# Convolutions and shifts beside the first projection, three preparation stages in one, masks beside attention, and norms with squares added on VectorE

### What does this kernel compute?

```python
h = rmsnorm(x, norm_gain); proj = h @ w_in
qkv = silu(causal_depthwise_conv(qkv, conv_w))          # delta rule: 4 taps, 768 channels
beta = sigmoid(b_logit); g = -exp(a_log) * softplus(a_logit + dt_bias)
v = layernorm(gelu(v), ln_gain, ln_bias)                # spatial gating, per group
s = gelu(u) * (tril(w_s) @ v + b_s) * silu(z)
rw = rw + mu * (shift_prev(rw) - rw)                    # time mix, 896 channels
w_log = ... w0 + tanh(wd) @ w_up;  a = sigmoid(a0 + ad @ a_up)
kc, vc = gelu(blocks @ w1) @ w2                         # sparse attention: compressed keys, values
o = gates of three attentions: compressed, selected, window
x = x + sum(sigmoid(merge_i) * (ys_i @ w_branch_i)) @ w_out
# then rms_norm, two layers: attention, gates, out, rms_norm, feed-forward
```

### What was edited?

- `rms`: all eight squares go to buffers of their own; VectorE adds them one after another, and TensorE multiplies by the ones once. With `ahead` (the first normalisation and the one before each conditioned layer's projections), the four pieces of the next weight chunk are split in the same stage.
- `vector_and_second`: the low part of row k is issued on VectorE behind the scaling of row k + 2, instead of after all eight rows. Three kinds of stage use it (first projection, projections of queries and keys, feed-forward).
- `first_projection`: the six convolutions with their SiLU, and the seven shifts, run between the tiles.
- `preparations`: compression, tables, spatial gating, the gates of the time mix and of the delta rule are one stage, before the attention. Its loads are issued by ScalarE and SP.
- `masks` run on GpSimd in the attention's block; the turns of the sparse attention's output move to the end of the operands, where also one buffer (`gu`) now shares that of another (`kp`).

```diff
     def rms(...):
-                for k in range(ND):
-                    if k >= 2:
-                        act.wait_ge(*self.mm_done.at(k - 1))
-                    act.activation(sq[:, k % 2, :], self.xT[:, k, :], ACT.Square).then_inc(*self.act_ready.one())
+                for k in range(ND):
+                    act.activation(sq[:, k, :], self.xT[:, k, :], ACT.Square).then_inc(*self.act_ready.step(("square", k)))
+                for _ in range(pieces):
+                    self.w.split_hi(act)
...
-                for k in range(ND):
-                    pe.wait_ge(*self.act_ready.at(k + 1))
-                    pe.matmul(self.bank[0][:], self.ones[:], sq[:, k % 2, :], start=k == 0,
-                              stop=k == ND - 1).then_inc(*self.mm_done.one())
+                pe.wait_ge(*self.dve_ready.after("total"))
+                pe.matmul(self.bank[0][:], self.ones[:], total, start=True, stop=True).then_inc(*self.mm_done.one())
...
+                for k in range(2, ND):
+                    seq(ins)
+                    dve.wait_ge(*self.act_ready.after(("square", k)))
+                    ins = dve.tensor_tensor(total, total, sq[:, k, :], ALU.add)
+                ins.then_inc(*self.dve_ready.step("total"))
+                for _ in range(pieces // 2):
+                    self.w.split_lo(dve)
                 dve.wait_ge(...)
                 dve.tensor_scalar(rs, self.bank[0][:], 1.0 / D, EPS, ALU.mult, ALU.add)
+                for _ in range(pieces - pieces // 2):
+                    self.w.split_lo(dve)
+    def vector_and_second(self, dve, second):
+        for k in range(ND + 2):
+            if k < ND:
+                self.vector_row(dve, k)
+            if k >= 2:
+                second(k - 2)
     def first_projection(self):
+        convolved, shifted = {6 + c: c for c in range(6)}, {12 + c: c for c in range(7)}
...
+                    if t - 2 in convolved:
+                        c = convolved[t - 2]
+                        act.wait_ge(*self.mixed_dve.after(("conv", c)))
+                        act.activation(qkvT[:, c, 3:], acc[:, c % 2, :], ACT.Silu)
...
-                norm.vector(dve)
-                while self.w.next_lo < self.w.pieces_until(("p1", "qkv"), 0):
-                    self.w.split_lo(dve)
-                for k in range(ND):
+                norm.vector_and_second(dve, second)
...
                     if self.w.next_lo < self.w.pieces_until(("p1", name), place[t] + 1):
                         self.w.split_lo(dve)
+                    if t - 1 in convolved:
+                        convolve(convolved[t - 1])
+                    if t - 1 in shifted:
+                        shift(shifted[t - 1])
     def preparations(self):      # one block; VectorE's order is:
+                # posT, blocks (4), low, g0, mean, centred, sq, var, 12 tables, seen,
+                gates(0)
+                gates(1)
+                # wT, normed (3), g (4), gated (4), kc, vc, y (2)
     def operands(self):
+                for c in range(2):
+                    for i in range(NT):
+                        ins = pe.transpose(self.bank[4 + c][:, i * P:(i + 1) * P], self.y_nsa[:, i, c * P:(c + 1) * P],
+                                           self.ident[:])
+                act.activation(self.ysT[:, 6:8, :].rearrange("p c t -> p (c t)"), two(4), ACT.Copy)
     def build(self):
-        self.rms("rms1", col("norm_gain"))
+        self.rms("rms1", col("norm_gain"), ahead=True)
         self.first_projection()
+        self.preparations()
         self.sparse_attention()      # self.attention("nsa", units, groups, beside=self.masks)
-        self.spatial_gating()
-        self.mixer_preparation()
         self.operands()
```

More of the change, by code:

```diff
@@ L565, in load, with rms @@
         self.end_stage("load")
-    def rms(self, name, gain, shift=None, by_class=False):
+    def rms(self, name, gain, shift=None, by_class=False, ahead=None):
         nc = self.nc
         keep = self.top
-        sq = self.take(2, T)
+        sq, total = self.take(ND, T), self.take(T)
         rs = self.scratch[:]
-        self.norm = Normalisation(self, gain, shift, rs, self.hT, by_class)
+        norm = self.norm = Normalisation(self, gain, shift, rs, self.hT, by_class)
+        pieces = PIECES_OF_CHUNK if ahead else 0
+        self.act_ready.order_of([("square", k) for k in range(ND)] + ["root"])
+        self.dve_ready.order_of(["total", "mean"])
         with nc.Block() as block:
@@ L630, in first_projection @@
         self.nsa_cmpT = self.take(T)
+        acc = self.take(2, T)
         assert self.top <= ARENA - 2 * SLOT
+        self.top -= 2 * T
+        qkvT, rwT = self.qkvT, self.rwT
+        convolved, shifted = {6 + c: c for c in range(6)}, {12 + c: c for c in range(7)}
+        self.mixed_dve.order_of([("conv", c) for c in range(6)] + [("shift", c) for c in range(7)])
+        self.mixed_act.order_of([("silu", c) for c in range(6)])
         NB = 8
@@ L735, in _ @@
                         dve.tensor_copy(self.ns[:, i, TM_VW:TM_VW + E], out[:, 0:E]).then_inc(*self.evac_dve.one())
+            @block.gpsimd
+            def _(pool):
+                pool.memset(qkvT[:, :, 0:3], 0.0).then_inc(*self.pool_order.one())
+                pool.memset(rwT[:, :, 0:1], 0.0).then_inc(*self.pool_order.one())
             @block.sync
@@ L745, in first_projection, with attention @@
         self.end_stage("p1")
-    def attention(self, name, units, groups, parts=1):
+    def attention(self, name, units, groups, parts=1, beside=None):
         nc = self.nc
@@ L912, in _ @@
                 steps((0, exps), (2, copy))
+            if beside is not None:
+                block.gpsimd(beside)
             @block.sync
@@ L918, in attention, with preparations, in_ring, in_h @@
         self.end_stage(name)
-    def sparse_attention(self):
+    def preparations(self):
         nc, a = self.nc, self.a
         NC = T // 16 - 1
-        keep = self.top
[L925 to L938, removed]
+        CH = 64
+        half = lambda j: slice(j * E, (j + 1) * E)
+        self.y_nsa = self.ysT[:, 0:2, :].rearrange("p k t -> p (k t)").rearrange("p (i c) -> p i c", i=NT)
+        ring = self.w.ring[:, :, :].rearrange("p s c -> p (s c)")
+        self.wa = ring[:, 0:2 * D].rearrange("p (i c) -> p i c", i=NT)
+        at = RING * SLOT - 9 * P - 64
+        def in_ring(*dims):
+            nonlocal at
+            n = math.prod(dims)
+            v = ring[:, at:at + n]
+            at += n
+            assert at <= RING * SLOT
+            return v if len(dims) == 1 else v.rearrange("p (a b) -> p a b", b=dims[1])
+        self.until, self.beyond, self.strict, self.same = (in_ring(P) for _ in range(4))
+        self.until_p, self.strict_p, self.ident_p = (in_ring(CH) for _ in range(3))
+        self.levels_p = in_ring(6, CH)
+        self.chunk_of = in_ring(2)
+        self.zeros = in_ring(CH)
+        self.beta = in_ring(NT, H)
+        self.g = in_ring(NT, H)
+        self.levels_full = ring[:, 2 * D:2 * D + 6 * P].rearrange("p (l u) -> p l u", u=P)
+        self.kcT = self.take(NC)
+        self.vc = self.take(E)
+        self.sel = self.take(H, T)
+        self.win = self.take(H, 3 * P)
+        self.cmp = self.take(NT, H, NC)
+        self.seen = self.take(NT, NC)
+        self.gsum = self.take(H)
+        keep = self.top
+        sel, win, cmp, seen = self.sel, self.win, self.cmp, self.seen
+        SLOPES = [2.0 ** (-8.0 * (h + 1) / H) for h in range(H)]
+        dist = self.scratch[:]
+        spare = self.hT[:, :, :].rearrange("p k t -> p (k t)")
+        taken = 0
+        def in_h(n, *dims):
+            nonlocal taken
+            v = spare[:, taken:taken + n * math.prod(dims)]
+            taken += n * math.prod(dims)
+            return v.rearrange("p (a b) -> p a b", a=n) if dims else v
+        w1, w2, pos_rows, posT = in_h(32, E), in_h(2, E), in_h(2, E), in_h(2, 32)
+        blocks, hidden = in_h(32, NC), in_h(2, NC)
+        gain, bias = self.take(MIX), self.take(MIX)
+        w_rows, wT = self.take(H, P), self.take(H, P)
+        y, sq = self.take(NT, MIX), self.take(NT, MIX)
+        mean, rstd = self.take(NT, H), self.take(NT, H)
+        groups = lambda x: x.rearrange("p i (g c) -> p i g c", g=H)
+        over = lambda x: x.unsqueeze(3).broadcast_to([P, NT, H, E])
+        u, v, z = (self.sg[:, :, j * MIX:(j + 1) * MIX] for j in range(3))
+        dtb, alog = self.take(H), self.take(H)
+        low, small = self.take(NT, H), self.take(NT, H)
+        w0a0, up = self.take(2 * MIX), self.take(MIX)
+        rwT = self.rwT
+        landed = [self.params_landed, self.x_landed, self.moved]
+        compress, gating, mixers = landed
+        mm, act_done, dve_done, pool_done = self.mm_done, self.act_ready, self.dve_ready, self.pool_ready
+        mm.order_of(["wT", "pos", ("wa", 0), "hidden0", "hidden1", ("wa", 1), "mixed0", "mixed1", "kc", "vc",
+                     ("y", 0), ("y", 1)])
```

(161 more changed lines are left out.)

407 lines of the change are left out of this document (132 added, 275 removed).

### What does the profiler show before the change?

The page is one execution under the profiler, slowest core; times in us unless marked ns, Lnnn a source line. Parts: engine busy times, 40 slices in busy tenths (PEclk is TensorE's granted clock), DMA queues, the critical chain, the costliest instruction groups (busy, mean ns, idle before and its releaser), DMA issues. The chain is left out here.

```text
span 3027.5 us, 38198 instructions
## 1 busy us (share of the span) xinstructions
PE 2655.7 (88%) x15105; PEld 2107.3 (70%) x15105; DVE 1578.1 (52%) x3003; ACT 1056.1 (35%) x2163; POOL 30.0 (1%) x70
## 2 busy tenths in 40 slices
PE   6977368699975998989998999979989999989999
PEld 4865257588754765777776888857657777768887
DVE  4314776676635548534336666445585343354444
ACT  3124332333225536444223222245454432232221
POOL 0000200000000000000000000000000000000000
PEclk8997689799987999999999999989999999999999
DMA  4210000366620120121324555212101213313230
GB/s 140 74 44 1 17 6 3 88 198 194 197 84 28 67 73 1 42 75 43 99 84 153 181 183 179 84 56 84 56 1 42 76 46 96 107 60 112 84 111 28
DMA packets 212219, 249.57 MB, mean 82 GB/s; under 512 B 13295, under 2 KB 125898, under 8 KB 212042
## 3 DMA queue, kind: packets, MB, share of 16 engines
q1 hardware_dynamic: 177056, 193.30, 19.7%
q10 hardware_dynamic: 34986, 53.84, 5.4%
HBM read 243.70 MB, written 2.10 MB: 81 GB/s over the span
## 5 line engine op out<-in xcount | busy, mean ns | idle before, releaser
L2048 ACT ACTIVATE weights_hi<-weight_ring 128x512 fp32r<-128x512 f32 (+1 forms) x240 | 143.9, 602 | 435.2 <-PE bank L2089 409.3
L2065 DVE TENSOR_TENSOR weights_lo<-weight_ring,weights_hi 128x512 fp32r<-128x512 f32 (+1 forms) x240 | 156.0, 653 | 236.2 <-ACT weights_hi L2048 236.2
L2815 ACT ACTIVATE weights_hi<-weight_ring 128x1024 fp32r<-128x1024 f32 x128 | 135.3, 1057 | 265.5 <-PE bank L2895 264.7
L2089 PE MATMUL bank<-h_hi,weights_hi 128*128 128x512 f32 x512 | 210.7, 411 | 16.9 <-DVE h_lo L2065 10.4
L2895 PE MATMUL bank<-h_hi,weights_hi 128*128 128x512 f32 x512 | 203.7, 398 | 19.4 <-DVE h_lo L341 19.4
L2374 PE MATMUL bank<-chunk_hi,h_hi 128*128 128x512 f32 x448 | 184.3, 411 | 30.4 <-DVE h_lo L341 26.0
L2089 PE MATMUL bank<-h_lo,weights_hi 128*128 128x512 f32 x512 | 205.0, 400 | 0.0
L2895 PE MATMUL bank<-h_lo,weights_hi 128*128 128x512 f32 x512 | 203.6, 398 | 0.0
L2089 PE MATMUL bank<-h_hi,weights_lo 128*128 128x512 f32 x512 | 202.8, 396 | 0.0
L2895 PE MATMUL bank<-h_hi,weights_lo 128*128 128x512 f32 x512 | 201.2, 393 | 0.0
L2895 PE MATMUL bank<-hidden_hi,weights_hi 128*128 128x512 f32 x512 | 200.0, 391 | 0.0
(11 more groups left out here) (474 smaller groups left out, 5372.9 us busy)
## 6 DMA issues: line engine op xcount, KB each, us to landing
arena<-in_ada_w ACTq DMA_DIRECT2D x48, 1024.0 KB, 5.1
weight_ring<-in_w_in SPq DMA_DIRECT2D x21, 2048.0 KB, 7.6
weight_ring<-in_w_in SPq DMA_DIRECT2D x65, 512.0 KB, 5.2
weight_ring<-in_w_mlp_up SPq DMA_DIRECT2D x16, 2048.0 KB, 8.7
weight_ring<-in_w_mlp_down SPq DMA_DIRECT2D x16, 2048.0 KB, 8.0
weight_ring<-in_w_out SPq DMA_DIRECT2D x6, 2048.0 KB, 7.9
weight_ring<-in_w_in SPq DMA_DIRECT2D x10, 1024.0 KB, 7.0
weight_ring<-in_w_branch_a SPq DMA_DIRECT2D x16, 512.0 KB, 6.4
```

The lines of the kernel that those rows point to most:

```text
L2048: act.activation(hi, src, ACT.Copy).then_inc(*hi_done.one())
L2065: dve.tensor_tensor(lo, src, hi.bitcast(F32), ALU.subtract).then_inc(*lo_done.one())
L2089: ins = pe.matmul(out, ws[a_][:, n % PIECES, k - k0, :], tile["x"][b_][:, k, :], start=k + a_ + b_ == 0, stop=last[n] and k == k1 - 1 and ...
L2815: act.activation(ws[0][:, t % 2], src[t // 4][:, :, c % 4 * P:c % 4 * P + P], ACT.Copy)\
```

### How long did it take before?

| what | us |
|---|---|
| time, median of 3 runs | 3028.54 (3027.52 to 3029.04) |
| the profiled execution's own time, and its span | 3029.41, 3027.5 |
| TensorE, weight load, VectorE, ScalarE busy | 2655.7, 2107.3, 1578.1, 1056.1 |
| first normalisation: first square to the end of the last exponential | 17.70 to 29.52 |
| first projection: first and last matmul | 40.41 to about 211 |
| VectorE busy in the 170 us from 41 to 211 | 48.57 |
| first load of the compression to first score of the attention | 212.1 to 246.0 |
| spatial gating, from its first load | 318.2 to 337.7 |
| mixer preparation, to the first table load of the operands | 337.8 to 374.8 |
| VectorE in convolutions and shifts (L1308, L1309, L1329, L1331) | 4.9 + 5.3 + 2.9 + 14.0 |

### Did it help?

The edit saved 2.4% of the run time.

The changed kernel takes 2953.26 us (median of 4 runs, 2952.81 to 2956.40) against 3028.06 us of the kernel before in the same job. The ratio is 0.9755, with a 95% interval of 0.9738 to 0.9772: 74.8 us less. The profiled execution's span is 2954.7 us, against 3027.5.

A forecast was written before the change was run, and what follows sets the result against it. TensorE is busy 88% of the span, but the change acts where it mostly waits on latency. Net 41 us from the preparation, 13 from normalisations and 21.5 from earlier starts sum to 75 us: 2954 us, range 2930 to 2980.

The forecast's parts named there:

- Convolutions and shifts are free beside the projection: First projection: about 27 us of VectorE work moves in at no cost, VectorE being busy 48.6 of 170 us.
- The way to the other side that was named: Convolutions delay bank copies and splits, TensorE stalls, merged chain takes 90 us, ending at 3035 us; slower given 0.02.
- Giving back: Operands lose 3 us to the moved turns, attention perhaps 2 to masks; preparation's gain of 46 becomes net 41.

### Why was the prediction right?

The forecast was 2954 us (2930 to 2980); 2953.26 us was measured. **The main cause is the preparation between the first projection and the operands: 90.5 us of it, outside the attention, became 45.1 us, 45.4 of the 74.8 us.** Two parts carry it. With the convolutions and shifts put back as a block of their own behind the projection, the block took 26.7 us and the projection stayed at 176.0 us. With the merged stage undone into four blocks, the four took 65.3 us in place of 45.1, for the same VectorE work (24.4 and 23.5 us). The two are 46.9 us together. They are no exact sum, since in the mixer preparation of before parameter loads and GpSimd's masks ran beside the convolutions.

- *The preparation, 91.6 us in three stretches, becomes 46: one load wait of 11 us, 24 us of VectorE work and 11 us of other waits.* Right in size, and by these parts. (The three stretches ran 1 us into other stages; the stages alone are the 90.5.) The trace has 14.3 us from the first load's issue to VectorE's first copy, 23.5 us of VectorE work and about 7 us of waits and tail. So the load wait came out 3 us longer and the other waits shorter by about as much.
- *Convolutions and shifts are free beside the projection.* Right, shown by the projection's 176.0 us with and without them. The way to the other side that was named, a stall of about 3 us on each of 13 tiles, did not come.
- *Giving back: 3 us in the operands, where the turns of the sparse output went, and 2 in the attention for the masks.* They were 1.0 and 0.6 us. Neither can be told from the changes of untouched stages: the operands took 45.3 us at a granted clock of 0.81 in the profile of the changed kernel, and 48.6 at 0.75 in that of a kernel that has them alike.
- *Seven normalisations give 13 us: squares added on VectorE and one multiplication in place of eight at 753 ns, 2.5 us for each, little where weight pieces are split.* They gave 8.8 us: 0.4 to 0.6 us in each of the three that also split weights, 1.3 to 2.8 in the other four. The term that was mis-sized is the one product that is left. The 753 ns are one pass, and a product has two: the row of the trace before counts 112 passes, 66.3 us, for seven times eight products, so the eight took 9.5 us in each normalisation. Before, the passes followed one another, with a median of 0.63 us. Now TensorE sits idle for the squares and the sum, and both passes run at the lower of the two clocks (granted clock 0.50 to 0.57 over the stages read, 0.50 being 1.2 GHz). Timeline of the first feed-forward's normalisation after:

```profile
1530.29 4.27 ACT L596 ACTIVATE arena<-xT 128x512 f32<-128x512 f32 x8
...
1532.20 4.33 DVE L617 TENSOR_TENSOR arena<-arena 128x512 f32<-128x512 f32 x6
...
1536.58 2.07 PE L607 MATMUL bank<-arena,ones 128*128 128x512 f32 x2 [8.65 <-DVE arena L617]
1538.69 0.69 DVE L622 TENSOR_SCALAR scratch<-bank 128x512 f32<-128x512 f32 x1 [2.17 <-PE bank L607]
```

  VectorE's sum ends 2.0 us behind the last square, and its next step comes 2.2 us later. At 0.63 us a pass the product would have taken 1.25 us, an estimate from the median before: 0.8 us less in each of the four. That is 3.3 us, where the four together lack 2.6 against the forecast's 2.5 each. In the other three VectorE is at the weight pieces while the product runs, and the split has a price of its own: in the kernel without the split ahead each took 1.0 us less. No run undoes the one product alone, so its share is argued from these rows. Busy time by stretch of the normalisation of the last feed-forward, before and then after (length in us, each engine's busy us and count for PE, PEld, DVE, ACT and POOL, granted clock, DMA share and rate):

```profile
2642.90:2657.70 14.80, 10.44 (x16) 3.68 (x16) 0.69 (x1) 7.47 (x11) 0.00 (x0) 0.77 0.39 142
```

```profile
2573.40:2585.40 12.00, 2.07 (x2) 0.50 (x2) 5.54 (x8) 6.81 (x11) 0.00 (x0) 0.57 0.49 175
```

  TensorE's work falls from 10.44 to 2.07 us, and the stage by only 2.8, since eight products ran beside the squares before and the one stands behind them.
- *The first projection gains 5.5 us, each later projection of queries 6, by starting the low parts behind the second scaled row and by splitting the first weight pieces earlier.* A row is one of the eight slices of activations, and its low part is what its high part leaves over. They gained 6.3, 6.8 and 7.4. The kernel with the low parts alone issued behind all eight scaled rows again shows both shares. It took 3.7, 2.1 and 2.1 us longer than the changed kernel: that is the interleaving. And it took 179.7, 112.2 and 112.2 us against 182.3, 116.9 and 117.4 of the kernel before, from which it differs there in the split ahead (and, in the first projection, in the convolutions, which cost nothing): 2.6, 4.7 and 5.2 us. So the split ahead carries most of the later projections' gain, and the interleaving most of the first one's. With the split ahead alone undone the three took 5.6, 6.8 and 6.7 us longer, which overstates it: in that kernel the pieces stand in front of the scaled rows, and VectorE begins 2.5 us into the stage, behind ScalarE's first piece, where the kernel before began at 0.1 us.
- *Each feed-forward stage gains 2 us, by the interleaving.* They gained 0.3 and 0.6. The step that failed is that the interleaved order alone was counted; its size was right. The change also puts the first weight's low part ahead of the scaled rows, where before it came behind them. Timeline of VectorE at the start of the first feed-forward stage, before (stage from 1604.7) and after (stage from 1540.9):

```profile
1604.80 5.39 DVE L316 SCALAR_TENSOR_TENSOR hT<-xT,mod_gains,scratch 128x512 f32<-128x512 f32 x8 [1.63 <-PEq L577]
1610.10 1.22 DVE L2844 TENSOR_TENSOR weights_lo<-weight_ring,weights_hi 128x1024 fp32r<-128x1024 f32 x1
```

```profile
1542.08 1.22 DVE L2871 TENSOR_TENSOR weights_lo<-weight_ring,weights_hi 128x1024 fp32r<-128x1024 f32 x1 [2.70 <-ACT weights_hi L2842]
1543.22 2.07 DVE L315 SCALAR_TENSOR_TENSOR hT<-xT,mod_gains,scratch 128x512 f32<-128x512 f32 x3
```

  The rows start 0.1 us into the stage before and 2.3 us after, behind ScalarE's first piece (about 1.1 us of waiting) and the split itself (1.2 us). The kernel with the low parts behind all rows differs from the kernel before, in these two stages, in the place of this split alone, and took 376.6 and 363.1 us against 374.8 and 360.8. So the moved split costs 1.8 and 2.3 us, and the interleaving gives 2.1 and 2.9 back.

Summed as forecast: 45.4 - 1.6 + 8.8 + 21.4 = 74.0 us against 75, with the normalisations 4 us and the feed-forward 3 us too high, the giving back 3 us too high and the projections 3 us too low. That the time lies in the range follows from the preparation; that it comes within 1 us of the forecast is luck, since these misses cancel.

### What carries over to other kernels?

A row of short stages that each begin with a load and end with a barrier is priced by its waits: here four such stages took 65.3 us for 24.4 us of work on their busiest engine, and one stage with all the loads at its head took 45.1. That stage may have more to give: by the kernel's text about 8 us of VectorE's work in it (the sums for the spatial gating and the tables, 224.9 to 233.5 us) wait for no load, and they stand behind work that does, while VectorE idles for the first 14.3 us. No run tried them first. Work whose inputs are ready while another engine is the limit belongs there, and a block of it behind the stage measures what it is worth. When an order is changed to feed an engine earlier, look at what stands first in the new order: in the feed-forward one wait ahead of the rows gave back most of what interleaving them had gained.

### What did the runs show of the hardware?

GpSimd's masks took less time beside the attention than beside the convolutions: 12.5 us against 20.7 us of busy time. Groups by line of GpSimd, before (beside shifts and convolutions on VectorE) and after (beside the attention):

```profile
L1237 POOL TENSOR_SCALAR_AFFINE_SELECT arena<-arena 128x128 f32<-128x128 f32 x11 | 7.1, 650 | 0.8
...
L1260 POOL COPY arena<-arena 64x384 f32<-64x384 f32 x2 | 1.5, 740 | 0.0
...
L1231 POOL MEMSET arena<- 128x768 f32 x1 | 0.7, 733 | 0.0
```

```profile
L1344 POOL TENSOR_SCALAR_AFFINE_SELECT weight_ring<-weight_ring 128x128 f32<-128x128 f32 x11 | 3.2, 295 | 0.8
L1365 POOL COPY weight_ring<-weight_ring 64x384 f32<-64x384 f32 x2 | 1.0, 508 | 0.0
...
L1338 POOL MEMSET weight_ring<- 128x768 f32 x1 | 0.7, 737 | 0.0
```

Selects and copies, which read SBUF, fell from 650 to 295 and from 740 to 508 ns; fills, which don't, stayed (733 and 737 ns). The VectorE work beside them had two inputs from SBUF in the convolutions and shifts; in the attention its operation on the scores reads one of them from a bank. The Trainium skill, "SBUF — State Buffer", section "SBUF: two separate sides", says that GpSimd and VectorE share a port pair under an exclusive lock, and that a VectorE operation with two SBUF inputs contends only with GpSimd operations that read SBUF. This trace agrees in that selects and copies got faster and fills did not. No run here changes the VectorE work alone. VectorE was also less busy beside the masks (7.3 of 14.7 us after, 19.0 of 23.0 before), and the masks' buffers moved from the arena to the weight ring, so the cause is argued, not shown.

The product behind an idle stretch was the other surprise: 1.06 to 1.22 us for each of its two passes, with a granted clock of 0.50 to 0.57 of 2.4 GHz in the stretches read (0.50 being the level of 1.2 GHz), where passes in a row had a median of 0.63 us.

The six loads that the merged stage waits for first took longer to issue with nine others beside them. VectorE's first work came 14.3 us behind the first issue; it was 10.6 us in the kernel before and 9.3 in the kernel with four blocks, where the six are alone. ScalarE issues them, and the two of the second compression weight took most of it. Timeline of its queue in the changed kernel, and then in the kernel with four blocks:

```profile
207.48 3.72 ACTq L1077 DMA_DIRECT2D hT<-in_nsa_cmp_w  x1
...
213.71 4.04 ACTq L1077 DMA_DIRECT2D hT<-in_nsa_cmp_w  x1
```

```profile
207.18 1.79 ACTq L1066 DMA_DIRECT2D hT<-in_nsa_cmp_w  x1
...
210.31 1.82 ACTq L1066 DMA_DIRECT2D hT<-in_nsa_cmp_w  x1
```

All six took 11.6 us to issue in the changed kernel, and 6.2 with the four blocks. The nine others go out by SP over the same time (206.2 to 213.4 us); that they are the reason is argued, since no run takes them away alone.
